# First HGRN chunk of a pass: preparation moved into the end of the pass before

### Which function is being tuned?

```python
for l in range(DEPTH):
    h = rmsnorm(x, norm_w[l])
    proj = jnp.einsum('bld,de->ble', h, w_in[l])
    (s5_x, s5_g, hg_q, hg_f, hg_i, hg_g, ml_..., rt_...) = jnp.split(proj, ...)
    s5_out, ... = s5_mixer(s5_x, ...)          # ends with y * sigmoid(y @ w_glu)
    # HGRN2: gated recurrence with a decay per channel, in chunks
    #   cum = cumsum(log_f);  decay[t, s] = exp(cum[t] - cum[s]) for s <= t
    #   scores = sum_k q[t, k] * decay[t, s, k] * k[s, k];  o = (q * exp(cum)) S + scores v
    ho, hg_new = chunked_gated_recurrence(silu(hg_q), 1 - exp(log_f), hg_i, log_f, state)
    # mLSTM and retention likewise
    mixed = concat([s5_out * silu(s5_g), head_norm(ho) * silu(hg_g), ...])
    x = x + mixed @ w_out[l]
```

### What does the change do?

Before the last S5 step `z` of a pass, the plan now has A0 of the next pass's first HGRN chunk; behind `z` it has AX; A1 goes ahead of the second remaining `mm` if there is one, and otherwise behind the rest of the list. The HGRN steps that are woven with the output projection start without these three. On VectorE, A0 of a first chunk also waits until all pieces of the query projection have been taken out of PSUM.

```diff
--- before.py
+++ after.py
@@ -228,7 +228,10 @@
         upto("hg_g", 1)
         out.extend(s5(n, "g"))
         upto("hg_g", 3 if n % 2 == 0 else 2)
-        return out + s5(n, "z") + todo
+        ahead = mix(n + 1, "hg")[:3]
+        i = [j for j, x in enumerate(todo) if x[1][0] == "mm"]
+        i = i[1] if len(i) > 1 else len(todo)
+        return out + ahead[:1] + s5(n, "z") + ahead[1:2] + todo[:i] + ahead[2:] + todo[i:]
 
     first = norm(0)
     if "s5" in parts:
@@ -251,7 +254,7 @@
             plan += weave(mix(n, "rt"), half + norm(n + 1))
             plan += s5_beside(n)
 
-            head = mix(n + 1, "hg")
+            head = mix(n + 1, "hg")[3:]
             filler = spread(outs(n), s5set(1)) if n == 0 else outs(n)
         else:
             done = [(("final",), t) for t in range(2 * NCH + 1)]
@@ -1925,6 +1928,9 @@
                     T, cc = chunk_len(c), cols(c)
                     if c:
                         dve.wait_ge(*scores.full.at(("hg", n, c - 1, 0)))
+                    else:
+                        for k in [k for k in pieces if k[:2] == (n, "hg_q")]:
+                            dve.wait_ge(*PB[bank_of[k]].free.at(k))
                     for i, w in [*enumerate(levels(c)), (7, None)]:
 
                         blk, at = (2 * w, w) if w else ((CH if c < NCH else DSEQ),) * 2
```

### What does the profiler show before the change?

One profiled execution on the slowest core, in us unless ns is written; L12 is line 12 of the kernel. 1 busy time (PEld: TensorE's weight loads), 2 busy tenths in 40 slices (PEclk: granted clock), 3 DMA queues, 4 the chain that ended last, 5 costly groups with the idle time before them and its releaser, 6 DMA issues. The chain is left out here.

```text
span 1705.4 us, 31187 instructions
## 1 busy us (share of the span) xinstructions
PE 1455.1 (85%) x12359; PEld 1283.1 (75%) x12359; DVE 864.5 (51%) x2618; ACT 525.9 (31%) x1105; POOL 395.4 (23%) x404
## 2 busy tenths in 40 slices
PE   1867899889796898897898989997989899789977
PEld 1756788678685887885787869876878898779756
DVE  6765745361693516435616542637256534644434
ACT  3435332242313423213323343323432432311011
POOL 3312323331001343131210134242200333221001
PEclk9978999978897999897789999997799999889768
DMA  6222123332134333183332333232313414348111
GB/s 159 88 74 64 51 77 123 98 111 78 34 108 128 88 78 86 28 121 88 99 87 65 107 100 101 85 120 78 109 35 120 123 53 126 126 67 189 51 35 53
DMA packets 177338, 154.02 MB, mean 90 GB/s; under 512 B 72385, under 2 KB 164873, under 8 KB 175401
## 3 DMA queue, kind: packets, MB, share of 16 engines
q1 hardware_dynamic: 106472, 80.58, 17.9%
q10 hardware_dynamic: 70720, 71.44, 14.7%
HBM read 126.45 MB, written 25.53 MB: 89 GB/s over the span
## 5 line engine op out<-in xcount | busy, mean ns | idle before, releaser
L1035 POOL TENSOR_TENSOR wlo<-wraw,whi 128x512 fp32r<-128x512 f32 (+1 forms) x224 | 295.3, 1350 | 500.8 <-ACT whi L1082 500.8
L2203 PE MATMUL psum<-whi,hhi 128*128 128x256 f32 (+1 forms) x896 | 281.8, 315 | 23.5 <-DVE r L1488 12.4
L2203 PE MATMUL psum<-wlo,hhi 128*128 128x256 f32 (+1 forms) x896 | 271.2, 303 | 0.0
L2203 PE MATMUL psum<-whi,hlo 128*128 128x256 f32 (+1 forms) x896 | 270.7, 302 | 0.0
L2198 PE MATMUL psum<-hhi,whi 128*128 128x288 f32 (+2 forms) x672 | 230.0, 342 | 2.9 <-DVE hlo L1539 1.6
L2198 PE MATMUL psum<-hhi,wlo 128*128 128x288 f32 (+2 forms) x672 | 219.5, 327 | 0.0
L2198 PE MATMUL psum<-hlo,whi 128*128 128x288 f32 (+2 forms) x672 | 219.4, 326 | 0.0
L2203 PEld LDWEIGHTS psum<-whi,hhi 128*128 128x128 f32 x896 | 190.0, 212 | 33.2 <-issue 29.9
L2203 PEld LDWEIGHTS psum<-wlo,hhi 128*128 128x128 f32 x896 | 190.3, 212 | 0.7 <-issue 0.5
L2203 PEld LDWEIGHTS psum<-whi,hlo 128*128 128x128 f32 x896 | 189.2, 211 | 0.0
L2511 PE MATMUL psum<-wraw,mixT 128*128 128x256 f32 x768 | 178.2, 392 | 9.3 <-DVE r L1495 6.7
(11 more groups left out here) (332 smaller groups left out, 2393.3 us busy)
## 6 DMA issues: line engine op xcount, KB each, us to landing
wraw<-in_w_in ACTq DMA_DIRECT2D x50, 1024.0 KB, 5.5
wraw<-in_w_out ACTq DMA_DIRECT2D x14, 1024.0 KB, 6.3
x<-xo SPq DMA_DIRECT2D x48, 128.0 KB, 2.3
r<-x SPq DMA_DIRECT2D x12, 512.0 KB, 5.0
r<-in_c_rot SPq DMA_DIRECT2D x4, 1088.0 KB, 7.6
wraw<-in_w_in ACTq DMA_DIRECT2D x4, 1056.0 KB, 5.5
r<-in_x_prompt SPq DMA_DIRECT2D x8, 512.0 KB, 5.1
r<-WTm SPq DMA_DIRECT2D x4, 1024.0 KB, 14.1
```

The costliest lines, as they stand in the source:

```text
L1035: nc.gpsimd.tensor_tensor(wlo[:, hslot[b], ks, 0:width], wraw[:, wslot[b], ks, 0:width], whi[:, hslot[b], ks, 0:width].bitcast(F32), ALU.s ...
L2203: mm = nc.tensor.matmul(bank.t[:, 0:width], x[:, kt, c], w[:, sl, kt, 0:width], start=first, stop=last)
```

### How fast was the old version?

| | |
|---|---|
| median of 3 runs | 1712.74 us (1707.12 to 1714.81) |
| profiled execution | 1707.25 us, span 1705.4 us |
| mean granted TensorE clock | 0.883 |
| TensorE matmul (PE) busy | 1455.1 us, 85% |
| VectorE (DVE) busy | 864.5 us, 51% |
| ScalarE (ACT) busy | 525.9 us, 31% |
| GpSimd (POOL) busy | 395.4 us, 23% |

### Did it help?

Slower: a run takes 0.59% more time than it did.

| | before | after |
|---|---|---|
| median of 20 runs each, same chip | 1705.56 us (1697.75 to 1714.81) | 1715.24 us (1710.97 to 1724.22) |
| ratio | 1 | 1.0059, 95% interval 1.0044 to 1.0074 |
| profiled execution: time, span | 1707.25, 1705.4 us | 1712.03, 1710.2 us |
| mean granted TensorE clock of that execution | 0.883 | 0.876 |

The kernel became slower by 0.6%, some 10 us. Single executions of either kernel scatter by 13 to 17 us, so the two profiled ones, 4.8 us apart, show where time went and not how much of it.

The account below looks back on a forecast made before the run. TensorE was taken to set the pace at the three hand-overs; losses of 1, 5 and 5.5 us sum to 11 to 12 us, less a little absorbed later. Forecast 1723 us, range 1710 to 1733.

Parts of the forecast that it names:

- the direction: Whole kernel: slower, chance 0.55; within 0.5% had 0.35 and faster 0.10.
- the sum: Over the three hand-overs: 11 to 12 us lost, less a little absorbed later.
- The reckoning of the hand-over: Last hand-over: TensorE waits 11.1 us instead of 2.33 and 1.84, 6.9 us more, net 5.5; scores start 3.7 us earlier.
- The pieces behind the scores covered later waits: TensorE: displaced output-projection pieces cover later waits for masked scores, 1.35 us at the last hand-over, 3.5 us at the first.
- The late gates: ScalarE, last hand-over: the last gate pieces queue behind the exponentials, which end at 1263.8; last gate estimated at 1265.5.
- The split over the three hand-overs: TensorE: 1 us lost at the first hand-over, 5 at the second, net 5.5 at the last.
- a little absorbed later: After the hand-overs: a little of the 11 to 12 us loss is absorbed later, no size given.

### Why was the prediction right on the direction and the sum, and where a step of it missed?

**Main cause.** Cutting the preparation off the head of the interleaved list made the HGRN scores TensorE's first instructions at each of the three hand-overs, ahead of two to four output-projection pieces that could have run while it waited. TensorE idled 30.9 us there instead of 15.9 us before the first scores, and the kernel went from 1705.56 to 1715.24 us, ratio 1.0059 (1.0044 to 1.0074). With this order alone, and no preparation moved, the ratio was 1.0147 and the idle time 43.8 us; with the preparation moved and the order put back it was 1.0021 and 15.5 us. So the order costs more than the whole loss, and the early preparation gave part of it back. The order also brings every later HGRN step one group sooner, and no run has the one without the other. But TensorE's idle time over the whole profiled execution rose by 7.3 us (250.3 to 257.6), less than the 15 us added ahead of the scores, so the steps behind them made up for part of it.

**The reckoning of the hand-over held.** It said that TensorE would stand idle for 11.1 us at the last hand-over and that the scores could start 3.7 us earlier. The trace shows 10.59 us, and products that end at 1270.07 instead of 1273.85, 3.8 us earlier. The differences fitted into VectorE's free time, and the exponentials followed S5's gate without a gap. The pieces behind the scores covered later waits, as it said: TensorE's waits for the masked scores (L2432 before, L2438 after; us in total, times, longest) fell by 5.3 us.

```profile
PE psum L2432 <- ACT ST L1379: 13.1, 5, 5.8
...
PE psum L2438 <- ACT ST L1382: 7.8, 2, 5.8
```

The forecast was 1723 us, 10.3 us or 0.6% above the median of 1712.74 that was then known from 3 runs; measured was 1715.24, 9.7 us or 0.6% above the 1705.56 of 20 runs. TensorE's instructions kept the order in which they were listed, although the pieces behind the scores could have run sooner: VectorE took out the last gate piece by 1265.85, and the 48 products of three pieces start at 1274.47, right behind the scores. The Trainium skill, TensorE: Matmul & The Clock Gate, Part 2 ("Step-by-step: what each phase is for"), says that matmuls stay in program order and only weight loads are pulled ahead; the trace agrees.

**The late gates are a real cost, but a hidden one.** The prediction said that the last gate pieces would queue behind the exponentials. They do, by 6.3 us. While TensorE waits for the HGRN products it needs none of their banks, and swapping the two in the change bought nothing (1.0101). With TensorE's old order the same swap is worth 0.6%: 1.0021 with the exponentials first, 0.9965 with the gates first.

**The split over the three hand-overs missed.** The prediction put 1, 5 and 5.5 us on them. A point where both kernels have done the same work is the first retention scores of the next pass; from S5's gate product to there the profiled execution after took 3.6 us more at the first hand-over, 3.1 us less at the second and 4.7 us more at the third. One execution each makes these numbers uncertain by several us, but part of the miss at the second has a visible cause. Before, TensorE there met two later waits:

```profile
988.26 0.36 PE L2203 MATMUL psum<-whi,hhi 128*128 128x264 f32 x1 [3.19 <-DVE r L1495]
...
1011.04 0.69 PE L2378 MATMUL psum<-const,r 128*128 128x128 f32 x2 [5.01 <-DVE small L1956]
```

The second of them is the wait for the last HGRN chunk's products. On VectorE before, they stood behind the mLSTM preparation (the first row ends it):

```profile
1006.56 0.06 DVE L1922 MEMSET small<- 4x1 f32 x1
1006.62 0.17 DVE L1942 COPY hdec<-r 128x2 f32<-128x2 f32 x1
```

After the change every HGRN step comes one group sooner among the fillers, and the same products start ahead of the mLSTM preparation, which starts at 1014.36:

```profile
995.88 0.90 DVE L1948 COPY hdec<-r 128x2 f32<-128x2 f32 x1
...
1014.36 0.68 DVE L1887 SCALAR_TENSOR_TENSOR r<-r 4x512 f32<-4x512 f32 x1 [6.42 <-ACT r L1348]
```

Both waits are gone from TensorE, and one new wait for a gate piece comes in:

```profile
1008.09 1.68 PE L2309 MATMUL psum<-const,r 128*4 128x128 f32 x8 [4.80 <-DVE r L1498]
```

That is 8.2 us of waits against 4.8, so 3.4 us came back 80 to 110 us behind the hand-over. The prediction looked only as far as the first outputs of the chunk; the rest of the interleaving was a term without a size, a little absorbed later.

**The clock was left out of the sum.** At the last hand-over the longer idle time also made the work behind it slower. Stretches at the last hand-over (us, busy time and instructions of TensorE, weight loads, VectorE, ScalarE, GpSimd; then granted clock, DMA share, GB/s), after:

```profile
1259.60:1265.00 5.40, 0.00 (x0) 0.00 (x0) 2.31 (x5) 5.05 (x7) 0.00 (x0) 0.94 0.00 0
1265.00:1270.20 5.20, 0.02 (x1) 0.02 (x1) 4.98 (x20) 0.38 (x1) 0.00 (x0) 0.50 0.00 0
1270.20:1275.20 5.00, 5.00 (x100) 4.11 (x101) 1.12 (x3) 1.00 (x5) 0.00 (x0) 0.50 0.02 3
1275.20:1280.20 5.00, 5.00 (x19) 4.15 (x18) 4.22 (x15) 2.98 (x3) 0.00 (x0) 0.72 0.00 0
1280.20:1285.20 5.00, 5.00 (x25) 4.41 (x24) 0.77 (x4) 2.50 (x6) 0.00 (x0) 1.00 0.23 78
```

The same pieces and the scores before, with the clock of their stretches:

```profile
1261.53:1272.10 10.57, 10.57 (x48) 9.00 (x48) 6.27 (x23) 6.57 (x6) 0.00 (x0) 1.00 0.01 2
1274.67:1276.60 1.93, 1.93 (x93) 1.51 (x92) 1.21 (x6) 0.45 (x2) 0.00 (x0) 1.00 0.19 68
...
1274.67 2.00 PE L2338 MATMUL psum<-QE,r 128*64 128x128 f32 x92
```

After the change the granted clock falls to 0.50 during the idle stretch, the lower of the two levels (1.2 instead of 2.4 GHz), and it is still there while the scores run. The scores took 3.09 us at that level and 2.00 us before, at 1.00; the three pieces took 12.34 us instead of 10.60. That is 2.8 us at this hand-over that the sum didn't hold. The Trainium skill, TensorE: Matmul & The Clock Gate, Part 1 ("What's actually happening"), says that idleness puts the clock at 1.2 GHz and activity releases it to 2.4 GHz; the trace agrees, with 0.50 in the idle stretch and 1.00 in the last one. Over the whole execution no such loss is left: TensorE was busy 1452.6 us after and 1455.1 us before. The kernel before had slow stretches of its own; at the second hand-over, behind a wait of 2.68 us, its clock was 0.69 over the next 5.4 us. The sum put no size on the clock or on the waits further on, and its shares for the hand-overs do not match the two profiles. That its total came within 1 us of the measured difference is in part luck.

**What stays open.** How the 10 us divide among the three hand-overs is not settled by one profile of each kernel. That the early preparation with the old order on TensorE is still 0.2% slower than before (1.0001 to 1.0041), at nearly the same idle time (15.5 against 15.9 us), fits the low clock behind its 5.47 us wait (three pieces in 13.51 us instead of 10.60) and TensorE's busy time of 1460.8 us against 1455.1, but no run tested that apart.

### To carry to other kernels

When work is taken out of a list that fixes each engine's order, look at what becomes first on the bottleneck engine: filler that hid the wait may end up behind it. Of the kernels measured here with the preparation moved, only the one that kept the pieces in front on TensorE and the gate pieces ahead of the exponentials on ScalarE was faster than before (0.9965). A reckoning at the place of the change should be followed to the next point where both orders have done the same work, since a shift in an interleaving removes and makes waits far behind it.

### What did the runs show of the hardware that was not expected?

A wait of 2.33 us at the last hand-over left the granted clock at 1.00, and the three pieces behind it took 10.60 us. In the run with the preparation early and TensorE's order kept, a wait of 5.47 us at the same place left it at 0.50 for the first 5 us of work:

```profile
1257.40:1262.80 5.40, 0.00 (x0) 0.00 (x0) 2.30 (x5) 5.05 (x8) 0.00 (x0) 0.92 0.00 0
1262.80:1267.80 5.00, 4.96 (x12) 3.97 (x13) 4.82 (x18) 0.37 (x1) 0.00 (x0) 0.50 0.01 3
```

The same three pieces took 13.51 us. The 3.1 us of added wait brought 2.9 us more in the work that followed, so they cost nearly twice their length. The length of a wait alone does not tell what follows. In the change with the gates put ahead of the exponentials, a wait of 1.90 us ahead of the second hand-over (from 882.8, with the clock at 1.00 until then) was followed by 0.55 over the next 3.7 us.
